# Solved blocks of 32 carry beta and double once in exact blocks; gate rows, convolution taps and Silu ride in an unrolled second projection

## The diff under test

1. `second_projection` is unrolled. The gates' product comes after chunk 3, their transposes after chunk 5; ScalarE's softplus work follows its split at step 6; VectorE runs the rows' steps from step 7, two per chunk, and three taps per chunk from step 4 (60 taps in all, now channel by channel); Silu follows on ScalarE. The separate stage `gate_rows` is gone; GpSimd copies three results into place at the end.
2. `mlstm` has no taps, `conv_and_turn` no Silu.
3. `delta_inverse`: beta multiplies the solver's factors and stands on its diagonal, so the solved blocks carry it. The first doubling uses 64 + 64 + 32 matmuls of 32x32 by 32 columns in place of 64 of 128x128 by 64, 64 of the same and 64 of 128x64 by 64. The multiplications by beta behind it are copies.
4. `mla_prepare` (twice, four token blocks each): the scaling of the keys moves from GpSimd to VectorE.

```diff
                 link(nc.vector.reciprocal(head_sums, head_sums))
-                if t >= 2:
-                    dve.wait_ge(k_ready, t - 1)
-                nc.vector.tensor_copy(key_scales[t % 2], head_sums[:, 8:16]).then_inc(key_scale, 1)
                 link(nc.vector.tensor_scalar(head_sums[:, 0:8], head_sums[:, 0:8], QK_MLA ** -0.5, None, ALU.mult))
...
                 nc.vector.tensor_tensor(x, turn[:, 0], turn[:, 1], ALU.add).then_inc(q_ready, 1)
+                k = by_head(k_tok[t % 2])
+                nc.vector.tensor_tensor(k[:, :, 0:HD], k[:, :, 0:HD], per_head(head_sums[:, 8:16], HD), ALU.mult)
+                nc.vector.tensor_tensor(k[:, :, HD:QK_MLA], spread(m.k_rope[:, t, :], HEADS), per_head(head_sums[:, 8:16], ROPE), ALU.mult)\
+                    .then_inc(k_ready, 1)
+                dve.wait_ge(k_ready, t + 1)
                 dve.wait_ge(q_ready, t + 1)
...
+    GATES_AFTER, TURN_AFTER, BACK_AFTER = 3, 5, 17
+    CONV_FROM, TAPS = 4, 3
...
+            for n in range(N_FM):
+                chunk(n)
+                if n == 0:
+                    enter_tensor(nc, m, s)
+                    token_tensor(nc, m, by_tok)
+                if n == GATES_AFTER:
+                    gate_products()
+                if n == TURN_AFTER:
+                    turn_gates()
+                if n == BACK_AFTER:
+                    turn_rows_back()
+            pe.wait_ge(biased, 3)
+            pe.wait_ge(moved, 3)
...
+            def soften():
+                for i, x in enumerate((xa, xf)):
+                    act.wait_ge(biased, i + 1)
+                    link(nc.scalar.activation(soft[i], x, ACT.Abs))
+                    link(nc.scalar.activation(soft[i], soft[i], ACT.Exp, scale=-1.0))
+                    nc.scalar.activation(soft[i], soft[i], ACT.Ln, bias=1.0).then_inc(soft_done, 1)
+                nc.scalar.activation(rate_of, a_log, ACT.Exp).then_inc(rate, 1)
+                nc.scalar.activation(m.beta, gates[:, :, GATE_ROWS:2 * GATE_ROWS], ACT.Sigmoid)
...
+            opened = 0
+            for n in range(SLOTS, N_FM):
+                if n + SLOTS < UNITS:
+                    split(n + SLOTS)
+                if n == TURN_AFTER + 1:
+                    act.wait_ge(rest_loaded, 32)
+                    soften()
+                while opened < CONV_CHUNKS and CONV_FROM * TAPS + (opened + 1) * CONV_K <= (n - 1) * TAPS:
+                    act.wait_ge(convolved, (opened + 1) * CONV_K)
+                    nc.scalar.activation(m.cv[:, opened, :], m.cv[:, opened, :], ACT.Silu)
+                    opened += 1
+            for u in range(N_FM + SLOTS, UNITS):
+                split(u)
+            for c in range(opened, CONV_CHUNKS):
+                act.wait_ge(convolved, (c + 1) * CONV_K)
+                nc.scalar.activation(m.cv[:, c, :], m.cv[:, c, :], ACT.Silu)
...
+            rows, tap = gate_rows(), 0
+            for n in range(N_FM):
+                store(n)
+                if n >= SLOTS and n + SLOTS < UNITS:
+                    split(n + SLOTS)
+                if n == GATES_AFTER:
+                    copy_gates()
+                if n == TURN_AFTER:
+                    add_bias()
+                if n == BACK_AFTER + 1:
+                    rows_out()
+                for i in range(TAPS):
+                    if n >= CONV_FROM and tap < CONV_CHUNKS * CONV_K:
+                        convolve(nc, dve, m, convolved, tap)
+                        tap += 1
+                    if n > TURN_AFTER + 1 and i < 2:
+                        next(rows, None)
+            for u in range(N_FM + SLOTS, UNITS):
+                split(u)
...
+        @block.gpsimd
+        def _(pool):
+            pool.wait_ge(row_ready, 3)
+            pool.wait_ge(all_done, 1)
+            nc.gpsimd.tensor_copy(m.rows[:, 5 * SEQ:6 * SEQ], neg_m)
...
+            nc.gpsimd.tensor_copy(m.rows[:, SEQ:2 * SEQ], G)
...
-                    for tap in range(2 * i, min(2 * i + 2, CONV_CHUNKS * CONV_K)):
-                        convolve(nc, dve, m, convolved, tap)
...
-    place, c = divmod(i, CONV_CHUNKS)
+    c, place = divmod(i, CONV_K)
...
-            for c in silus:
-                nc.scalar.activation(m.cv[:, c, :], m.cv[:, c, :], ACT.Silu).then_inc(silu_done, 1)
...
             pe.wait_ge(qk_copied, LANES)
...
+            for d in range(DIRS):
+                pe.wait_ge(y_copied, d + 1)
+                for u in range(2):
+                    early, late = rows_of(d, u)
+                    for t in range(TB):
+                        for h in range(GH):
+                            n = d * TB + t
+                            last = nc.tensor.matmul(by_block(m.bank[early, d, :])[:, t, h, :], off[late, n, h, early], y[late, n, h, late],
+                                                    start=True, stop=True)
+                last.then_inc(z1_done, 1)
+            for d in range(DIRS):
+                pe.wait_ge(z1_copied, d + 1)
+                pe.wait_ge(x_copied[d], 1)
+                for u in range(2):
+                    early, late = rows_of(d, u)
+                    for t in range(TB):
+                        for h in range(GH):
+                            n = d * TB + t
+                            last = nc.tensor.matmul(by_block(m.bank[early, 2 + d, :])[:, t, h, :], x[early, n, h, early], z1[early, d, t, h, :],
+                                                    start=True, stop=True)
+                last.then_inc(y_done, 1)
+                early, late = rows_of(d, whole_half(d))
+                for t in range(TB):
                     for h in range(GH):
...
+                        n = d * TB + t
+                        last = nc.tensor.matmul(by_block(m.bank[late, 4 + d, :])[:, t, h, :], z1[early, d, t, h, :], x[early, n, h, early],
+                                                start=True, stop=True)
                 last.then_inc(x_done, 1)
+            pe.wait_ge(y_filled, DIRS)
             for t in range(TB):
-                pe.wait_ge(y_filled, 2 * (t // 2 + 1))
                 for d in range(DIRS):
                     early, late = halves(d)
                     n = d * TB + t
                     for h in range(GH):
-                        last = nc.tensor.matmul(m.bank[early, t, h * HALF:(h + 1) * HALF], off[late, n, h, early], y[late, n, h, late],
+                        last = nc.tensor.matmul(m.bank[early, (6, 7, 0, 1)[t], h * HALF:(h + 1) * HALF], off[late, n, h, early], y[late, n, h, late],
                                                 start=True, stop=True)
...
+            def spread_blocks(to, of, d, which, done):
+                of_slot = of.rearrange("p (s c) -> p s c", c=SUB)
+                for b in which:
+                    last = nc.scalar.copy(to[sub(b), d * TB:(d + 1) * TB, :, sub(b)].rearrange("p n h c -> p (n h) c"),
+                                          of_slot[group(d, b), slots(b), :])
+                last.then_inc(done, 1)
...
+            act.wait_ge(y_turned, 1)
+            spread_blocks(y, compact, 0, range(4), y_copied)
+            act.wait_ge(x_turned, 1)
+            spread_blocks(x, turned, 0, (0, 1, 2), x_copied[0])
+            act.wait_ge(y_turned, 2)
+            spread_blocks(y, compact, 1, range(4), y_copied)
             for d in range(DIRS):
...
+                act.wait_ge(z1_done, d + 1)
                 for u in range(2):
-                    last = nc.scalar.copy(x[sub(2 * u + late), n:n + 2, :, sub(2 * u + early)], fill_bank(k, 1)[sub(u), :, :, sub(u)])
-                last.then_inc(x_filled, 1)
+                    early, late = rows_of(d, u)
+                    last = nc.scalar.copy(z1[early, d], by_block(m.bank[early, d, :]))
+                last.then_inc(z1_copied, 1)
+            for d in range(DIRS):
+                act.wait_ge(x_done, d + 1)
+                early, late = rows_of(d, whole_half(d))
+                nc.scalar.copy(x[late, d * TB:(d + 1) * TB, :, early], by_block(m.bank[late, 4 + d, :])).then_inc(x_filled, 1)
...
+            link(nc.vector.transpose(beta_turned, beta_of_slot))
+            link(nc.vector.tensor_copy(solved[:, 0::SUB + 1], beta_turned))
...
-                link(nc.vector.scalar_tensor_tensor(off[:, n], heads(m.kk[:, t, :]), -1.0, decay[n % 4], ALU.mult, ALU.mult))
-                if n >= 4:
-                    dve.wait_ge(gathered, n - 3)
-                nc.vector.tensor_tensor(scaled[n % 4], off[:, n], per_head(beta(d)[:, t, :], P), ALU.mult).then_inc(off_ready, 1)
+                nc.vector.scalar_tensor_tensor(off[:, n], heads(m.kk[:, t, :]), -1.0, decay[n % 4], ALU.mult, ALU.mult).then_inc(off_ready, 1)
...
+            by_column = turned.rearrange("p (i r) -> p i r", r=SUB)
+            link(nc.vector.tensor_tensor(by_column, by_column, spread(beta_turned, SUB), ALU.mult))
...
-                    nc.vector.tensor_tensor(y[sub(b), d * TB:(d + 1) * TB, :, sub(b)].rearrange("p n h c -> p (n h) c"),
```

(178 more changed lines are left out.)

210 lines of the change are left out of this document (50 added, 160 removed).

## What the kernel has to compute

```python
# first block, latent attention: k is scaled by its norm per token and head
k = jnp.concatenate([k_nope, jnp.broadcast_to(k_r[:, :, None, :], ...)], axis=-1)
k = rms_norm(k, gain_k)
# second block
p = _rmsnorm(x, norm1_g[l]) @ w_in[l]
(gq, gk, gv, gz, ga, gb, mq, mk, mv, mo, mi, mf) = jnp.split(p, offsets, axis=-1)
qkv = jax.nn.silu(_conv_centred(jnp.concatenate([q, k, v], axis=-1), conv_w))   # 5 taps per channel
g = -jnp.exp(a_log) * jax.nn.softplus(a + dt_bias)
beta = jax.nn.sigmoid(bb)
# delta rule, for chunks of 64 tokens, each head and both directions of time
g = jnp.cumsum(g, axis=-1)
a_mat = jnp.where(strict, jnp.einsum("bhncd,bhnsd->bhncs", k * beta[..., None], k) * decay, 0.0)
t_mat = lax.linalg.triangular_solve(eye + a_mat, eye, left_side=True, lower=True)
u = jnp.einsum("bhncs,bhnse->bhnce", t_mat, v * beta[..., None])
# mLSTM: decays from cumulated log-sigmoid of f and from i, running maximum as stabiliser
```

## Baseline

| what | value |
|---|---|
| median of runs | 4913.28 us |
| the profiled execution's own time | 4911.87 us |
| span of the profiled execution | 4910.0 us |
| one chunk of the projection (from one split on VectorE, 3044.15, to the next, 3049.59) | 5.44 us |
| VectorE in it: store 0.69 us, split 1.23 us | 1.92 us |
| ScalarE in the gate rows' stage, 3076.15 to 3088.21: six table loads of 1.28 us and eight activations | 12.1 us |
| VectorE in the gate rows' stage, its own operations | about 17 us |
| 12 Silus with their table load at the start of `conv_and_turn` (3185.49 to 3193.14) | 7.65 us |
| busy share of the span: TensorE / VectorE / ScalarE / GpSimd | 87 / 55 / 30 / 23% |

### Profiler output for the unedited kernel

One profiled execution on the slowest core, in us unless ns is written; L12 is line 12 of the kernel. 1 busy time (PEld: TensorE's weight loads), 2 busy tenths in 40 slices (PEclk: granted clock), 3 DMA queues, 4 the chain that ended last, 5 costly groups with the idle time before them and its releaser, 6 DMA issues. The chain is left out here.

```text
span 4910.0 us, 53404 instructions
## 1 busy us (share of the span) xinstructions
PE 4281.6 (87%) x18680; PEld 3003.5 (61%) x18680; DVE 2684.1 (55%) x4818; ACT 1465.7 (30%) x2610; POOL 1142.9 (23%) x1177
## 2 busy tenths in 40 slices
PE   7999888999999999889999999668957777777777
PEld 6888755878878879556878878367712222222222
DVE  4424568444434434576444342766667676666763
ACT  3222345232222232444232221342312222222222
POOL 0000203000000001003000000001077777777775
PEclk9999889999999999889999999768989999999999
DMA  3322101222322322002222322001299999999998
GB/s 118 102 86 97 43 1 43 94 87 97 102 83 96 102 101 72 18 7 78 80 103 94 102 79 77 1 1 43 74 403 409 409 410 409 409 408 404 405 402 327
DMA packets 199924, 795.14 MB, mean 162 GB/s; under 512 B 23728, under 2 KB 24240, under 8 KB 186544
## 3 DMA queue, kind: packets, MB, share of 16 engines
q0 software_dynamic: 147456, 536.94, 27.6%
q1 hardware_dynamic: 52272, 255.77, 15.4%
HBM read 790.52 MB, written 2.10 MB: 161 GB/s over the span
## 5 line engine op out<-in xcount | busy, mean ns | idle before, releaser
L3432 PE MATMUL bank<-arena 128*128 128x512 f32 x2016 | 994.7, 618 | 332.8 <-DMA arena<-peer_v,arena 332.4
L109 PE MATMUL bank<-arena_rounded,weights_rounded 128*128 128x512 f32 (+1 forms) x3072 | 1202.3, 391 | 17.1 <-DVE weights_rounded L1685 6.5
L111 PE MATMUL bank<-arena_rounded,weights_rounded 128*128 128x512 f32 (+1 forms) x3072 | 1198.3, 390 | 0.0
L3432 PEld LDWEIGHTS bank<-arena 128*128 128x128 f32 x2016 | 344.6, 189 | 978.7 <-DMA arena<-peer_v,arena 728.2
L110 PE MATMUL bank<-h_t_rounded,weights_rounded 128*128 128x512 f32 x1872 | 729.7, 390 | 0.0
L109 PEld LDWEIGHTS bank<-arena_rounded,weights_rounded 128*128 128x128 f32 x3072 | 577.4, 188 | 143.7 <-issue 9.4
L111 PEld LDWEIGHTS bank<-arena_rounded,weights_rounded 128*128 128x128 f32 x3072 | 577.3, 188 | 124.2
L3396 POOL DMA_INDIRECT weights<-peer_u,arena x512 | 482.0, 941 | 274.6 <-issue 136.1
L3396 POOL DMA_INDIRECT arena<-peer_v,arena x512 | 485.9, 949 | 207.3 <-issue 108.7
L3456 ACT ACTIVATE arena<-const_sb,arena 128x128 f32<-128x128 f32 x504 | 190.1, 397 | 960.3 <-PE bank L3432 644.6
L110 PE MATMUL bank<-arena_rounded,weights_rounded 128*128 128x512 f32 (+1 forms) x1200 | 469.4, 391 | 0.0
(11 more groups left out here) (499 smaller groups left out, 5732.8 us busy)
## 6 DMA issues: line engine op xcount, KB each, us to landing
weights<-ffn_wi SPq DMA_DIRECT2D x80, 1024.0 KB, 4.8
weights<-ffn_wo SPq DMA_DIRECT2D x88, 512.0 KB, 3.5
weights<-merge_w SPq DMA_DIRECT2D x48, 768.0 KB, 4.3
weights<-w_in_tok SPq DMA_DIRECT2D x12, 1488.0 KB, 6.4
weights<-w_in_fm SPq DMA_DIRECT2D x30, 512.0 KB, 3.5
arena<-ffn_wi SPq DMA_DIRECT2D x8, 1024.0 KB, 7.8
arena<-w_in_qk SPq DMA_DIRECT2D x16, 512.0 KB, 3.7
weights<-w_out SPq DMA_DIRECT2D x16, 512.0 KB, 4.7
```

The costliest lines, as they stand in the source:

```text
L109: nc.tensor.matmul(out, left[0], right[0], start=start, stop=False)
L111: return nc.tensor.matmul(out, left[1], right[0], start=False, stop=stop)
L3432: last = nc.tensor.matmul(m.bank[:, PE_BANK[t % 2] + b, :], diagonal[:, n, :], row_v[n][:, b * SEQ:(b + 1) * SEQ], start=False, stop=stop)
```

## Expected

The prediction took the stages to follow one another strictly, so every microsecond taken from them reaches the end. Inverse -29, gate rows -19, mLSTM -12, Silu -3 and latent keys +5 sum to -58 us: 4855 us, range 4835 to 4878.

## Timing with the edit

Run time went down by 1.7%.

The changed kernel takes 4837.6 us (median of 8 runs, 4831.8 to 4843.8); the kernel before, run beside it, 4920.2 us (median of 8). The ratio is 0.983 with a 95% interval of 0.9814 to 0.9847: about 83 us or 1.7% less. The other 11 us are not placed: the median of the kernel before was 4920.2 us here and 4911.2 and 4914.3 us beside the experiments.

A forecast was written before the change was run, and what follows sets the result against it.

The forecast's parts named there:

- Keys: Latent keys in `mla_prepare`: two VectorE operations, about 1.1 us, in each of eight blocks, less the dropped copy: 5 us more.
- mLSTM: mLSTM stage: 60 taps go, about 39 of VectorE's 82 us, and TensorE becomes the limit: 12 us less.
- Inverse: `delta_inverse`: stretch behind the solve falls from 53 to 24 us, scaling and lane loop counted in: net 29 us less.
- The factors' scaling: In `delta_inverse`: the scaling of the factors costs 1.3 us more.
- the lane loop: In `delta_inverse`: the lane loop gives about 1 us back.
- Gate rows: Stage of 29 us hides behind the projection, less 9 us for stalls and 1.5 us for GpSimd's copies: net 19 us less.
- VectorE's overload: In the projection: about 6.1 us of VectorE work per chunk for some seven chunks, against TensorE's 5.44; within 9 us of stalls.
- The rival: Projection stalls lower TensorE's clock; a dozen chunks at double length cost 65 us, kernel about 4920 us; chance of slower 0.02.

## Looking back

### Why the prediction was right, and where its terms missed

**The main cause.** The time fell because work of VectorE, ScalarE and GpSimd that had stretches to itself, or paced TensorE, left the line of stages, and because the first doubling of the inverse became cheap. By part, from profiled executions: the gate rows behind the projection, with every other change left out, give 19.6 us (whole kernel 4892.4 us against 4914.3); taps out of the mLSTM 18.5 us (79.4 us with the taps put back, 60.9 without); the changed inverse alone 22.0 us (whole kernel 4889.0 us against 4911.2); the keys' scaling on VectorE 9.0 us in the changed kernel, 10.0 alone; Silu 1.9 us. They sum to 71.0, of 71.7 us between the profiles.

**The total** was forecast as 58 us less, 4855 us, range 4835 to 4878; it is 4837.6 us. Direction and range held, but three terms were mis-sized, and one of them had the wrong sign. That the time lies in the range is in part luck: beside it the kernel before took 4920.2 us and not 4913.3, so by the medians 82.5 us were saved, more than the 78 us that the range allowed for, and the inverse's missing 7 us hid part of what the keys (13 us) and the mLSTM (6 us) gave beyond their forecast.

**Keys: +5 us forecast, -8 measured, wrong sign.** I added VectorE's two new operations and took its other work as given. (Even so its terms come to 7.4 us: 1.1 us less the copy's 0.17, times eight.) But VectorE's scaling of the queries had taken 1.83 us because GpSimd multiplied beside it; alone it takes 0.96 us. With the scaling moved and GpSimd given idle multiplications, the gain of 10 us that the moved scaling alone had from the first key stage to the norm went away. The key stages themselves, each to the attention's first reduction, fell from 37.1 to 34.8 and from 36.2 to 33.3 us, though VectorE does more in them: 5.2 us. The other 3.8 lie in the attentions behind them, where TensorE's lower clock level is granted for less time (from the end of the first key stage to the start of the second 75.1 us against 81.9; from there to the norm 81.9 against 92.2). Why it is granted there less, no run isolates; between the stages an execution with the scaling still on GpSimd had 75.1 us too. The changed kernel reached the first key stage 1.0 us later, which takes the sum to -8; no changed code stands before it, and over the eight profiled executions that point varies from 550.2 to 554.1 us.

**mLSTM: -12 forecast, -18.3 measured.** The convolution's 60 taps left VectorE in this stage. I expected TensorE to become the limit after about 12 us, from its busy share at a granted clock of 0.78. That window held 28 us of the gate rows' stage, with the clock at its lower level; over the mLSTM alone the clock was 0.89, and it rose to 0.98 once VectorE stopped holding TensorE back. The scores' matmuls waited 12.0 us for VectorE's weightings before and 1.2 us after:

```profile
L2241 PE MATMUL bank<-arena 128*128 128x384 f32 (+3 forms) x62 | 26.2, 526 | 12.1 <-DVE weights L2295 12.0
```
```profile
L2295 PE MATMUL bank<-arena 128*128 128x384 f32 (+3 forms) x62 | 21.0, 458 | 1.4 <-DVE weights L2349 1.2
```

TensorE's busy time in the stage also fell, from 60.7 to 56.7 us, with less of it at the lower level. With the taps put back the stage took 79.4 us, at a clock of 0.89 again.

**Inverse: -29 forecast, -22 measured.** I expected smaller matmuls in the first doubling to bring the stretch behind the solve from 53 to 24 us. The mechanism was right, the size of one term not. I priced the 160 matmuls of 32x32 at the time of 160 records, 8 us; an f32 matmul is two records, so they are 320 records, and took 17.5 us. The stretch behind the solve took 30.3 us in place of 24, so the rest of it came out some 3 us below what I had assumed. The first doubling's matmuls had taken 36.8 us (14.2 + 14.7 + 7.9), so most of the gain is theirs; what the copies in place of multiplications give, no run separates. The factors' scaling cost 1.3 us as forecast; the lane loop gave nothing back: VectorE waits for ScalarE there, 9.1 us in seven waits, against 4.7 us in six before.

**Gate rows: -19 forecast, -20.4 in the changed kernel, right, for one wrong reason.** I charged the projection 9 us of stalls, for ScalarE's softplus work ahead of a split (the cast and subtraction that prepare TensorE's next weights) and for VectorE's added work. Of the 10.2 us measured, the late split behind ScalarE's work and table loads and its clock loss are about 7.5 us and the transposes 2.4. VectorE's overload, which I had counted in, cost nothing: it works with only 0.15 us of idle time from 2941.5 to 2988.4 us, and TensorE doesn't wait for it again. With the softplus work cut in three and VectorE's load unchanged, the projection lost 5.4 of its 10.2 extra us. With the taps taken out and the softplus work unchanged, it changed by 0.2 us.

**The rival** that the clock falls for a dozen chunks of the projection, which would have ended slower, didn't come: one stretch of 6.8 us at the lower level began in the stall of 4.5 us.

### What to carry to other kernels

In a line of stages, price an engine's work by where it stands: 39 us of VectorE's taps cost 18.5 us in a stage that VectorE paced and 0.2 us behind chunks that TensorE bounds. Work on the engine that feeds a loop must come in pieces shorter than the loop's slack: 12 us in one piece on ScalarE cost about 7.5 us of the projection, and in three pieces a wait of 1 us was left. Before pricing new matmuls by old ones, divide records by instructions of the code: here each f32 matmul left two. Before giving GpSimd an elementwise share of VectorE's work, look whether VectorE's own two-input operations beside it are longer than elsewhere at the same shape.

### What the runs showed of the hardware

- VectorE's 128x768 multiplication with both inputs in SBUF took 0.96 us alone, 1.83 beside a GpSimd multiplication that began 0.02 us earlier, and 1.71 beside one that began 0.14 us earlier; a 128x256 one took 0.42 and 0.72 us.
- f32 matmuls of 32x32 by 32 columns took 54 ns a record and those of 64x64 by 64 columns 67 ns, both at the lower clock level, two records each. Consecutive ones used the same 32x32 block of the array here; whether alternating blocks would overlap wasn't tried.
- A stage's granted clock followed its pacing: 0.89 with the taps in the mLSTM, with an idle stage or the projection ahead of it, and 0.98 without them.
